# Second block's first output projection: from plain float32 products to three products of high and low parts

## The edit

The 80 products at line 2735 (plain, k = 4 to 7 of groups 0 to 3 and all k of groups 4 to 11) become triples of parts; the sixteen products of `mix_pe` stay plain. The mixed vector gets a high part `oHm` and a low part `oLm`, the latter in the place of `aT`. For k = 4 to 7 the parts are made directly from PSUM: ScalarE casts a bank to `oHm`, VectorE subtracts it from the bank into `oLm` (`mix_rest`). For k = 0 to 3 ScalarE casts `aT` to `oHm` and VectorE subtracts in place (`mix_split`), for tokens 512 to 767 in `mix_dve` and for the others behind group 1. The four weight pieces get a high part (ScalarE) and a low part (VectorE). Groups 6 and 7 are written interleaved: first half of 6, first half of 7, second half of 6, second half of 7. The FFN's first high part waits for `outp0` 6 in place of 1.

```diff
-    pieces512(A["ret_ssd_w_out_2"][0], lambda c: (S("outp0"), 6 * c + 6))
+    his = [Xr[:, 0:2048], Rr[:, 10240:12288], Xr[:, 2048:4096], Xr[:, 0:2048]]
+    for c in range(2):
+        for r in range(2):
+            piece(A["ret_ssd_w_out_2"][0][512 * r:512 * r + 512, 512 * c:512 * c + 512], (S("outp0"), 6 * c + 6), his[2 * c + r])
...
+    oHm = [HI[:, 2048:2816], HI[:, 2816:3584], Rr[:, 3840:4608], Rr[:, 3072:3840]] + [Rr[:, 768 * j:768 * j + 768] for j in range(4)]
+    oLm = ATr[:, :].rearrange("p (k t) -> p k t", k=8)
+
+    def mix_low_of(k, t):
+        return (k - 3 + 4 * (t > 3)) if k > 3 else 9 + k + 4 * (t < 4)
...
         p.wait_ge(S("mixed_T_copy"), i - 3)
+        if i >= 12:
+            p.wait_ge(S("mix_low"), i - 11)
...
-        a.cast(aT[:, k, 128 * t0:128 * (t0 + nt)], bk(MIX_BANK(i), 128 * nt), inc=S("mixed_T_copy"))
+        to = aT[:, k, :] if i < 8 else oHm[k]
+        a.cast(to[:, 128 * t0:128 * (t0 + nt)], bk(MIX_BANK(i), 128 * nt), inc=S("mixed_T_copy"))
+
+    def mix_rest(v, i):
+        k, j = MIX_T[i]
+        ts_ = slice(*((0, 512), (512, 768))[j])
+        v.wait_ge(S("mixed_T_copy"), i + 1)
+        v.tt(oLm[:, k, ts_], bk(MIX_BANK(i), (512, 256)[j]), oHm[k][:, ts_].bitcast(F32), ALU.subtract, inc=S("mix_low"))
+
+    def mix_split(v, k, ts_):
+        v.wait_ge(S("mix_high"), k + 1)
+        v.tt(oLm[:, k, ts_], aT[:, k, ts_], oHm[k][:, ts_].bitcast(F32), ALU.subtract, inc=S("mix_low"))
...
+            if i == 8:
+                high(a, RWO, (S("y_s"), 6))
             if i >= 8:
...
         answer(a, g8[:, 0:6], g8[:, 0:6], ACT.Sqrt)
+        a.wait_ge(S("state_s"), 10)
+        high(a, RWO + 1, (S("z_gated"), 6), (S("inter_used_s"), 10))
         for i in range(8, 16):
             mix_turned(a, i)
+        for k in range(4):
+            a.cast(oHm[k], aT[:, k, :], inc=S("mix_high"))
+        high(a, RWO + 2, (S("ssd_norm"), 6))
+        high(a, RWO + 3, (S("outp0"), 6))
...
             v.stt(y, y, g8[:, t:t + 1], snw, ALU.mult, ALU.mult, inc=S("ssd_norm"))
+        v.wait_ge(S("mixed_T"), 9)
+        low(v, RWO)
+        low(v, RWO + 1)
+        for i in range(8, 16):
+            mix_rest(v, i)
+        for k in range(4):
+            mix_split(v, k, slice(512, 768))
...
+        def half(g, r):
+            c, t = g // nt, g % nt
+            ts_ = slice(128 * t, 128 * t + 128)
+            if r == 0:
                 p.wait_ge(S(f"gated_out{l}"), g - 3)
...
+            wh, wl = parts(p, first_w + 2 * c + r)
+            for k in range(4 * r, 4 * r + 4):
+                p.wait_ge(*((S("o_low"), k + 1) if l else (S("mix_low"), mix_low_of(k, t))))
+                xs = (oH(k)[:, ts_], oL[:, k, ts_]) if l else (oHm[k][:, ts_], oLm[:, k, ts_])
+                for i, (a_, b_) in enumerate(three([xs], [(wh[:, k % 4, :], wl[:, k % 4, :])])):
+                    ins = p.e.matmul(bk(g % 4), a_, b_, start=k == 0 and i == 0, stop=k == 7 and i == 2)
+            if r:
                 p.up(ins, S(f"outp{l}"))
                 if c and t:
                     tail_pe(p, hns[(t - 1) % 2], 6, 7)
+
+        for g in range(2 * nt):
+            if l == 0 and g < 4:
+                half(g, 1)
+            elif l == 0 and g in (6, 7):
+                if g == 6:
+                    for r in range(2):
+                        half(6, r)
+                        if r == 0:
+                            half(7, 0)
+                else:
+                    half(7, 1)
+            else:
+                for r in range(2):
+                    half(g, r)
...
-                high(a, FFN[l], (S(f"outp{l}"), 1))
+                high(a, FFN[l], (S(f"outp{l}"), (6, 1)[l]))
...
                 v.tt(hv, hv, x, ALU.add, inc=S(f"res_add{l}"))
+                if l == 0 and g == 0:
+                    low(v, RWO + 2)
+                if l == 0 and g == 1:
+                    for k in range(4):
+                        mix_split(v, k, slice(0, 512))
+                if l == 0 and g == 5:
+                    low(v, RWO + 3)
```

More of the change, by code:

```diff
@@ L68 @@
     a_high=("x_high", 8), a_high0=("a_high", 6), a_high1=("a_high0", 6),
-    wv_high=("silu", 16), cut=("wv_high", 2), gu_silu0=("cut", 2), gu_silu1=("gu_silu0", 44), ac_high0=("rowsA", 16), ac_high1=("ac_high0", 11), qk6_copy=("qkT_copy", 8),
+    wv_high=("silu", 16), cut=("wv_high", 2), mix_high=("cut", 2), gu_silu0=("mix_high", 4), gu_silu1=("gu_silu0", 44), ac_high0=("rowsA", 16), ac_high1=("ac_high0", 11), qk6_copy=("qkT_copy", 8),
     q_high=("qk6_copy", 12), m_high=("act1", 16), proj6_copy=("m_high", 4), q_pe_copy=("proj6_copy", 18),
@@ L77 @@
     gated_r=("gated", 4), y_sum_s=("gated_r", 6), z_gated=("y_sum_s", 6), v_mid=("combined", 4), gated_out0=("z_gated", 6),
-    gated_out1=("gated_out0", 12), res_add0=("added1", 8), res_add1=("res_add0", 12), wv_low=("hidden", 16), gu_mul0=("wv_low", 2), gu_mul1=("gu_mul0", 44),
+    gated_out1=("gated_out0", 12), res_add0=("added1", 8), res_add1=("res_add0", 12), wv_low=("hidden", 16), mix_low=("wv_low", 2), gu_mul0=("mix_low", 16), gu_mul1=("gu_mul0", 44),
     ac_low0=("rowsD", 16), ac_low1=("ac_low0", 11), down_mul0=("y_copy0", 16), down_mul1=("down_mul0", 72),
@@ L2723, in ffn_pe @@
         hns = [hnP[l][:, 1024 * j:1024 * j + 1024] for j in range(2)]
[L2724 to L2730, removed]
-                p.wait_ge(S(f"gated_out{l}"), g - 3)
[L2732 to L2741, removed]
+        def half(g, r):
+            c, t = g // nt, g % nt
+            ts_ = slice(128 * t, 128 * t + 128)
+            if r == 0:
+                p.wait_ge(S(f"gated_out{l}"), g - 3)
+            wh, wl = parts(p, first_w + 2 * c + r)
[5 more added lines that the diff above has]
+            if r:
                 p.up(ins, S(f"outp{l}"))
```

## The computation

```python
o = concat(retention, rms_norm(ssd * silu(z), ssd_norm_w)) @ ret_ssd_w_out   # 768 tokens x 1024
h = h + m[2] * o
h = h + m[5] * swiglu(modulate(rms_norm(h), m[3], m[4]), w_ffn_gate, w_ffn_up, w_ffn_down)
...
```

## Baseline

| | us |
|---|---|
| three runs | 2406.85, 2408.61, 2413.27 |
| median | 2408.61 |
| profiled execution | 2409.81 |
| its span on the core | 2408.0 |
| TensorE busy in the span | 2268.2 (94%) |
| VectorE busy | 1157.0 (48%) |
| ScalarE busy | 767.1 (32%) |
| GpSimd busy | 213.4 (9%) |
| mean granted clock of TensorE | 0.986 of full speed |

### Its profile

The page is one execution under the profiler, slowest core; times in us unless marked ns, Lnnn a source line. Parts: engine busy times, 40 slices in busy tenths (PEclk is TensorE's granted clock), DMA queues, the critical chain, the costliest instruction groups (busy, mean ns, idle before and its releaser), DMA issues.

```text
span 2408.0 us, 31379 instructions
## 1 busy us (share of the span) xinstructions
PE 2268.2 (94%) x13072; PEld 1739.9 (72%) x13072; DVE 1157.0 (48%) x1847; ACT 767.1 (32%) x1312; POOL 213.4 (9%) x192
## 2 busy tenths in 40 slices
PE   8999999889999998999999999999989988999998
PEld 5674773334879886478888888867777767788886
DVE  2335641113866677245334243345667564444444
ACT  2335211113433353142111211124556563222222
POOL 0000011101140062000000000001102050000000
PEclk9999999999999998999999999999999999999999
DMA  9946769998212112212121221203010012323231
GB/s 351 369 148 242 286 237 413 417 411 336 83 37 71 53 45 101 83 53 71 53 70 58 66 70 53 70 18 95 1 58 1 18 70 81 103 88 105 88 101 57
DMA packets 142044, 308.91 MB, mean 128 GB/s; under 512 B 16342, under 2 KB 73022, under 8 KB 129488
## 3 DMA queue, kind: packets, MB, share of 16 engines
q1 hardware_dynamic: 131072, 278.43, 32.1%
q0 software_dynamic: 10096, 26.34, 3.1%
q10 hardware_dynamic: 736, 2.15, 0.2%
HBM read 401.20 MB, written 14.74 MB: 173 GB/s over the span
## 4 chain that ended last, share of the span: by engine, by line
PE 61%; DVE 10%; ACT 3%; issue 1%; POOL 0%; DMA 0%; DVEq 0%; ACTq 0%
PE PS L141 35%; PE PS L2797 11%; PE PS L2735 3%; PE PS L1657 3%; PE PS L153 2%; PE PS L3384 2%; PE PS L3305 1%; DVE X L111 1%; DVE Rr L111 1%; PE PS L2741 1%; DVE sm L122 1%; DVE H L111 1%; PE PS L147 1%; PE PS L2673 1%; DVE rest L111 1%
## 5 line engine op out<-in xcount | busy, mean ns | idle before, releaser
L141 PE MATMUL PS<-at,wH 128*128 128x512 f32 (+1 forms) x2144 | 563.9, 352 | 1.9 <-DVE at L111 1.9
L141 PEld LDWEIGHTS PS<-at,wH 128*128 128x128 f32 x2144 | 378.9, 190 | 56.9 <-issue 1.6
L141 PE MATMUL PS<-at,rest 128*128 128x512 f32 (+1 forms) x1072 | 376.6, 351 | 0.0
L2797 PE MATMUL PS<-wH,ac 128*128 128x512 f32 x880 | 277.8, 393 | 3.3 <-DVE hn L111 3.3
L111 DVE TENSOR_TENSOR rest<-ring,wH 128x2048 fp32r<-128x2048 f32 x66 | 150.4, 2291 | 211.1 <-ACT wH L134 210.5
L141 PEld LDWEIGHTS PS<-at,rest 128*128 128x128 f32 x1072 | 203.0, 189 | 27.1
L134 ACT CAST wH<-ring 128x2048 fp32r<-128x2048 f32 x66 | 124.6, 1907 | 264.5 <-PE PS L2797 199.8
L2797 PEld LDWEIGHTS PS<-wH,ac 128*128 128x128 f32 x880 | 165.2, 188 | 43.0 <-DVE hn L111 8.4
L2797 PE MATMUL PS<-rest,ac 128*128 128x512 f32 x440 | 171.4, 390 | 0.0
L111 DVE TENSOR_TENSOR hn<-PS,gate 128x512 f32<-128x512 f32 x120 | 83.0, 692 | 104.4 <-PE PS L2797 99.4
L111 DVE TENSOR_TENSOR sil<-sil,PS 128x512 f32<-128x512 f32 x66 | 39.5, 599 | 172.0 <-PE PS L141 172.0
(11 more groups left out here) (454 smaller groups left out, 4453.6 us busy)
## 6 DMA issues: line engine op xcount, KB each, us to landing
R<-in_w_gate_up_dram SPq DMA_DIRECT2D x25, 1024.0 KB, 14.6
R<-in_w_gate_up_dram ACTq DMA_DIRECT2D x25, 1024.0 KB
ring<-in_w_ffn_gate_dram SPq DMA_DIRECT2D x22, 1024.0 KB, 5.5
ring<-in_w_ffn_up_dram SPq DMA_DIRECT2D x22, 1024.0 KB, 5.5
ring<-in_w_ffn_down_dram SPq DMA_DIRECT2D x22, 1024.0 KB, 5.0
ring<-in_w_gate_up_dram SPq DMA_DIRECT2D x18, 1024.0 KB, 15.8
ring<-in_w_gate_up_dram ACTq DMA_DIRECT2D x18, 1024.0 KB
ring<-in_w_ada_dram SPq DMA_DIRECT2D x16, 1024.0 KB, 7.7
```

Of the source, the lines that this page charges most:

```text
L141: ins = self.e.matmul(out, l, r, start=k == 0, stop=k == len(pairs) - 1)
L2797: ins = p.e.matmul(bk(4 + n_dn % 3), a_, b_, start=start and i == 0, stop=stop and i == len(terms) - 1)
```

## Expected

TensorE bounds half 0; in half 1 a VectorE-ScalarE chain lies 0.1 us from it. Sum 4.7 - 4.7 - 0.5 + 2.2 + 0.7 + 1.7 = +4.1 us: 2412.7 us against the median, eight in ten from 2405 to 2419.

## Measured

The kernel needs nearly the same time, 0.23% more.

| | us |
|---|---|
| before, 20 runs beside the changed kernel | median 2407.47 (2403.78 to 2413.61) |
| after, 20 runs | median 2413.22 (2408.88 to 2424.3) |
| ratio | 1.0023, 95% interval 1.0014 to 1.0032 |
| span of the profiled execution, before and after | 2408.0 and 2413.8 |

The account below looks back on a forecast made before the run.

Parts of the forecast that it names:

- Part 1: First output projection: a plain product costs 0.859 us, a triple of parts 0.680; 80 products save 14.3 us of TensorE time.
- Part 2: Start of the projection: two low parts wait for the plain products, so the first product comes at 980.8 us, +4.7 us.
- Part 3: Column half 0, to group 6's evacuation: 44 triples take 29.9 us; the 4.7 us gained cancel the start's loss.
- (a): Clock fall in the gap 974.4 to 978.2 us, waiting for mix_low before the first product: +2.2 us.
- Part 4: Column half 1: evacuations stay 7.84 us apart by the VectorE-ScalarE chain, so cheaper products save only 0.5 us.
- Part 5: Casts of RWO and RWO+1 beside other work, in the reverse scan and after: hidden, 0 us; 1.9 without the first cover.
- Part 6: TensorE's clock: three gaps longer than 2.2 us make it fall, each fall costing 1.7 to 2.5 us of TensorE time.
- (b): Clock fall behind half(7,1), while the first tile's transposes wait 4.4 us until 1017.94 us: +0.7 us.
- (c): Clock fall before the FFN's first products, where TensorE waits 2.6 us for a_low 4: +1.7 us.
- The slower rival: Clock falls in every gap of half 1, a tile costing 0.4 to 1.2 us more: +5.5 to +10.3 us, chance 0.12.
- TensorE bound: Rival: TensorE bounds the projection throughout, so the whole 9.5 us is gained, 2399 us; chance 0.04.
- no or one fall: Rival: the clock falls at most once in the three new gaps; -0.5 to +1.7 us, about 2409 us; chance 0.20.

Follow-up runs that it names:

- e4: Changed kernel with VectorE's evacuation and residual addition of groups 8 to 11 moved up into the previous tile's normalization; median 2409.88 us, ratio 1.0010.
- e3: Changed kernel with VectorE's order turned: low part of RWO+1 first, low part of RWO last, without the wait for mixed_T; median 2411.42 us, ratio 1.0011.
- e6: Changed kernel with the third product of each triple left out for groups 8 to 11, so part of the computation is missing; median 2417.17 us, ratio 1.0035.
- e5: Kernel before, with plain products, with VectorE's evacuation and addition of groups 8 to 11 moved up; 2411.09 us beside 2409.14 for before, ratio 1.0003.
- e1: Changed kernel with plain filler products of a zero weight written into TensorE's three long gaps; median 2414.53 us, ratio 1.0021.
- e8: e7 with the evacuations moved up in the second layer's projection as well; 2399.57 us, ratio 0.9970 to the kernel before.
- e7: Changed kernel with the orders of e3 and e4, and ScalarE's cast of the FFN's first weight ahead of its wait; 2402.46 us, ratio 0.9965.
- e9: e8 with two zero-weight filler products behind group 7 of the first projection; 2400.08 us, ratio 0.9957 to the kernel before.

## Review

### Why the prediction was right

The forecast of 2412.7 us met 2413.22 us by the medians, and the shift of +4.1 us met +4.5 us in the stretch and 5.5 us in the whole. That the two times lie only 0.5 us apart is in part luck: the median it was added to, 2408.61 us of three runs, is 1.1 us above that of 20 runs, and makes up for most of what the shift lacked. In the stretch the terms are each within 0.5 us of what was read, some above and some below. Step by step:

- **Part 1, price of a product: right.** The third and fourth run of e4 have 24 instructions in 5.46 us, 0.682 us a triple.
- **Part 2, the start: right.** First product at 980.53 us, foretold 980.8. Terms were off against each other: VectorE began 0.5 us sooner (972.37) and the first `mix_rest` took 0.61 us, not 0.69; but the transposes of steps 12 to 15, at a granted clock of 0.50, ended only at 980.08, where their last two were put at 0.4 us behind VectorE, and ScalarE's copy of 0.38 us behind them had no term. The first evacuation came at 985.26 us, and no wait for it is in the chain, as foretold.
- **Part 3, half 0: right.** The gain there and the loss at the start cancel. Without fall (a) the 44 triples take 30.25 us (e3), foretold 29.9.
- **Part 4, half 1: right,** and shown from three sides: fewer products leave the 7.84 us as they are (e6), a shorter chain with cheap products gives 6.3 us (e4), a shorter chain with plain ones 7.75 us (e5). Reading the timeline of VectorE, not the busy shares, decided this. TensorE had 45.02 of 45.40 us busy and was still only one of two bounds 0.1 us apart; taken as the only one it would have given 2399 us. The Trainium skill ("Perfetto Trace Analysis", Identifying the Most-Contended Engine) says to optimize the engine of highest occupancy first. It also says there that the busy share of matmuls is no measure of how far TensorE is from its best, and asks for its arithmetic rate and the busy share of its weight loads instead; the latter was 21.51 of 45.40 us, below VectorE's 25.81. The prediction's rival used the first half of this alone. Neither share shows the chain.
- **Part 5, the covers: right.** The cast of RWO stands at 938.43 us in ScalarE's timeline of the changed kernel, and the plain products began at 955.93 us, in before at 955.82 us:

```profile
938.43 1.88 ACT L134 CAST Xr<-ring 128x2048 fp32r<-128x2048 f32 x1
```

- **Part 6, the clock: right in number and place, sizes off.** (a) cost 1.5 to 1.8 us (31.75 us against 30.25 in e3 and 29.9 worked out), not 2.2, since half of its 6.8 us (977.0 to 983.8) lay ahead of the first product. (b) cost 1.2 us, not 0.7. (c) cost 1.8 us, foretold 1.7, but ahead of it stood not one wait of 2.6 us but two of 1.29 and 1.37 us with transposes between. By the trace the first of them, like that of 0.67 us a tile before, ended with VectorE's scalings out of PSUM (`sil`), which come 1.3 us behind `hn`: the prediction let the transposes start at `hn`. The prices of (b) and (c) are shown by e1, that of (a) by e3 and e8 against e7 and e9. The sign "TensorE waiting for hn before every tile" was wrong for two of the tiles: fall (b) had used up their slack.
- **Not foreseen: 1.8 us behind the FFN.** The prediction had everything behind the FFN's first product move by the same amount. It moved by 4.0 us there and by 5.8 at the end. The unchanged part takes 854.8 to 860.6 us over the ten profiles, the longer the more of it is at 0.50, and after (857.8) stands 1.2 us above before. e4, e8 and e9, which contain the change, have 854.8 to 855.5 us. So it isn't a fixed price of the cheaper products. Whether the changed kernel meets more falls there than the kernel before can't be told from single profiles, but all runs have a mean granted clock: 0.981 over the 20 of after, 0.984 to 0.985 over two sets of before. That is an estimated 14 to 18 us more at 0.50, and the three falls of the stretch alone make 17.1. So the medians give no sign of further falls, and 1 us of the 5.5 stays unexplained. e6 has the lowest mean clock of all (0.9795) beside the highest median; why it meets more falls stays open.
- **A sum that does not come out.** The slower rival, by its own terms (-0.5, falls at 2.5 + 1.2 + 2.5, four tiles at 0.4 to 1.2 us), is +7.3 to +10.5 us, not +5.5 to +10.3. The forecast doesn't rest on it.

The rivals: "TensorE bound" is refuted; "falls in every gap of half 1" did not come either, since the waits of 0.67 and 1.29 us left the clock at 1.00 and the tiles at 7.84 us; "no or one fall" and "slower products" did not happen.

### What to carry to other kernels

Cheaper work on a busy engine is worth nothing where a serial chain over other engines has the same period: read the distance between two recurring instructions of the other engines, and shorten the chain (here by taking one evacuation while VectorE waits for ScalarE) together with the work. A low part written over its source waits for the last reader of the source, so what doesn't depend on it belongs ahead of it. And a gain that opens gaps on TensorE pays some of it back to the clock, 1 to 2 us a fall here.

### What the runs showed of the hardware

- Single executions drifted apart by up to 8 us ahead of the stretch, which no edit explains. Six transposes of the mixed vector in the reverse scan start at 938.60 us in before, at 936.78 in e3 and at 944.84 in e7, and the plain products end at 972.4, 970.6 and 978.6 us, in all three 33.8 us behind. Between the two the clock fell at different moments: 15.6 us behind these transposes in before, 11.6 in after and e7, 17.3 in e1 (there the plain products ended 32.9 us behind them). Shifts of a few us at one place must be measured from a near event, not from the start.
- A fall could be postponed without being avoided. e1 kept 1.00 until 982 us with four fillers and fell then. In the gap behind group 7 there was no fall with two fillers (e9).
- In half 1 waits of 0.67 and 1.29 us in the changed kernel left the clock at 1.00. The one of 4.53 us ahead of the first tile did not, nor one of 3.10 us in e6. Ahead of the FFN the same wait of 1.86 us was followed by a fall in e8 and by none in e7 and e9.
